# Moving the phase-ending LayerNorm from the first to the third lane of the next phase

## What was changed

`finish(s - 1)` stands on VectorE and on ScalarE. It moves from the end of lane 0 to the end of lane 2; on VectorE it also moves from ahead of `gates` to behind it. `add_sums(2 * s - 1)`, which completes `acc`, stays in lane 0.

```diff
+NORM_LANE = 2
...
                     gates(s, it)
-                    if it == 0 and s:
+                    if it == NORM_LANE and s:
                         finish(s - 1)
...
                     choose(s, it)
                     if it == 0 and s:
                         add_sums(2 * s - 1)
+                    gates(s, it)
+                    if it == NORM_LANE and s:
                         finish(s - 1)
-                    gates(s, it)
```

## What the kernel has to compute

```python
def layer_norm(x, g, b):
    mu = x.mean(-1, keepdims=True)
    var = jnp.square(x - mu).mean(-1, keepdims=True)
    return (x - mu) * lax.rsqrt(var + LN_EPS) * g + b

def peer_one_block(xb):                      # 128 tokens
    q = (xb @ w_q).reshape(128, 8, 2, 128)
    s = jnp.einsum('thpd,hpnd->thpn', q, sub_keys)
    sv, si = lax.top_k(s, 16)
    cand = sv[:, :, 0, :, None] + sv[:, :, 1, None, :]
    ...
    fs, fi = lax.top_k(cand, 16)
    experts = ...                            # rows of u and v, 128 per token
    g = jax.nn.softmax(fs, axis=-1)
    hid = jax.nn.gelu(jnp.einsum('td,thkd->thk', xb, u[experts]))
    return jnp.einsum('thk,thkd->td', g * hid, v[experts])

for l in range(2):
    h = layer_norm(ALPHA * h + token_mixers(h), ln1_g[l], ln1_b[l])
    h = layer_norm(ALPHA * h + peer_ffn(h), ln2_g[l], ln2_b[l])
```

## The kernel as it stood

| | |
|---|---|
| device time, median of 3 runs | 3745.74 us (3728.59 to 3745.81) |
| the profiled execution | 3711.84 us, span 3710.0 us |
| TensorE matmul busy | 2966.9 us (80%) |
| VectorE busy | 2502.7 us (67%) |
| GpSimd busy | 1829.6 us (49%) |
| ScalarE busy | 836.1 us (23%) |
| indirect DMA queue (expert rows) | 1073.84 MB, 72.5% of the 16 DMA engines' span |
| panel queue (weights) | 217.94 MB, 15.8% |
| mean DMA rate | 349 GB/s |

### Its profile

How to read it: one execution, slowest core, us unless ns; L and a number is a source line. 1 busy time by engine, 2 the same in 40 slices (tenths; PEclk the granted TensorE clock), 3 DMA queues, 4 the chain that set the end, 5 groups by cost and what they waited for, 6 DMA issues and landing times. The chain is left out here.

```text
span 3710.0 us, 32851 instructions
## 1 busy us (share of the span) xinstructions
PE 2966.9 (80%) x10272; PEld 1895.4 (51%) x10272; DVE 2502.7 (67%) x5301; ACT 836.1 (23%) x2378; POOL 1829.6 (49%) x1508
## 2 busy tenths in 40 slices
PE   8989677797798867776789868788689877777776
PEld 6678434366586534255477534257478533322222
DVE  1311566787777776788877876787877876664445
ACT  2310122222210122222210122222220022222222
POOL 0000134686566533476667534577666634445553
PEclk9889799998799989998789989999789889999999
DMA  4334499999799999999999989999889999899997
GB/s 155 108 91 154 161 410 389 389 385 391 283 358 409 385 366 381 398 386 409 351 360 409 409 344 381 402 378 395 331 306 409 409 359 379 345 406 421 421 422 329
DMA packets 281581, 1295.97 MB, mean 349 GB/s; under 512 B 31809, under 2 KB 32065, under 8 KB 211777
## 3 DMA queue, kind: packets, MB, share of 16 engines
q0 software_dynamic: 216576, 1073.84, 72.5%
q1 hardware_dynamic: 64256, 217.94, 15.8%
q10 hardware_dynamic: 576, 2.10, 0.1%
HBM read 1291.65 MB, written 2.10 MB: 349 GB/s over the span
## 5 line engine op out<-in xcount | busy, mean ns | idle before, releaser
L1150 DVE CUSTOM_DVE_ANT_0 ring<-ring,hp 128x1024 f32<-128x1024 f32 x1024 | 1237.1, 1221 | 539.1 <-DMA ring<-in_peer,eidx 538.5
L789 PE MATMUL bank<-ring,dg 128*128 128x512 f32 x2464 | 1150.5, 616 | 440.8 <-ACT dg L885 417.0
L1117 POOL DMA_INDIRECT ring<-in_peer,eidx x960 | 1161.5, 1210 | 573.8 <-issue 266.8
L1112 POOL DMA_INDIRECT ring<-in_peer,eidx x544 | 667.9, 1228 | 1273.7 <-PE bank L789 491.0
L789 PEld LDWEIGHTS bank<-ring,dg 128*128 128x128 f32 x2464 | 463.8, 196 | 1117.7 <-issue 1077.2
L555 PE MATMUL bank<-xt,panel 128*128 128x256 f32 x4096 | 935.1, 387 | 21.9 <-ACT xt L891 5.4
L555 PEld LDWEIGHTS bank<-xt,panel 128*128 128x128 f32 x4096 | 792.4, 195 | 144.5 <-issue 15.5
L1155 DVE SCALAR_TENSOR_TENSOR acc<-ring,wgt,acc 128x1024 f32<-128x1024 f32 x408 | 520.5, 1287 | 60.8 <-DMA ring<-in_peer,eidx 57.0
L869 ACT ACTIVATE ge<-hid 128x2 f32<-128x2 f32 x272 | 55.9, 205 | 880.2 <-DVE hid L1150 880.1
L885 ACT ACTIVATE dg<-cst,wgt 128x128 f32<-128x128 f32 x616 | 212.9, 394 | 90.9 <-DVE wgt L1144 57.7
L630 PE MATMUL bank<-dg,ex 128*128 128x128 f32 x640 | 103.2, 329 | 93.6 <-DVE dg L1407 44.8
(11 more groups left out here) (168 smaller groups left out, 2007.1 us busy)
## 6 DMA issues: line engine op xcount, KB each, us to landing
panel<-in_panels SPq DMA_DIRECT2D x368, 512.0 KB, 6.8
ring<-in_peer,eidx POOLq DMA_INDIRECT x1504, 12.1
work<-in_rel_bias SPq DMA_DIRECT2D x16, 512.0 KB, 7.0
gb<-in_ln_g SPq DMA_DIRECT2D x8, 512.0 KB, 7.4
gb<-in_ln_b SPq DMA_DIRECT2D x8, 512.0 KB, 10.4
panel<-in_keys SPq DMA_DIRECT2D x16, 256.0 KB, 6.1
work<-in_x SPq DMA_DIRECT2D x4, 512.0 KB, 4.4
out<-work ACTq DMA_DIRECT2D x4, 512.0 KB, 5.5
```

The costliest lines, as they stand in the source:

```text
L789: ins = mm(pa[t * 2 + half][:, :], dg[:, i % DIAGS, :], v_row[:, half * 512:(half + 1) * 512], start=(n == group[0]), stop=(n == group[-1]))
L1112: pool.indirect_dma_start(ring[:, slot:slot + 2, :].rearrange("p a b -> p (a b)"), None, t_in["peer"], bass.IndirectOffsetOnAxis(ap=eidx[: ...
L1117: pool.indirect_dma_start(ring[:, slot, :], None, one_row, bass.IndirectOffsetOnAxis(ap=eidx[:, which, t, c:c + 1], axis=0)).then_inc(row_ ...
L1150: v.tensor_tensor_reduce(row, row, hp[:, t, :], 1.0, 0.0, ALU.mult, ALU.add, hid[:, t, c:c + 1]).then_inc(used, 1)
```

## A guess before measuring

The prediction took DMA to bound the kernel where the change acts: 9.1 us lost less 3 us won, about 6 us in each of phases 1 to 3, some 18 us on 3745.7; forecast 3762 us, between 3735 and 3785.

## On the chip

The edit cost 0.56% of the run time.

| | before | after |
|---|---|---|
| device time, median | 3739.72 us (8 runs, 3728.59 to 3746.08) | 3760.3 us (8 runs, 3754.02 to 3765.72) |
| ratio | | 1.0056, 95% interval 1.0042 to 1.007 |
| the profiled execution | 3711.84 us | 3762.78 us |

The kernel became 20.6 us slower. The two profiled executions differ by 50.9 us, more than the medians, so the cause is read from single stretches and not from their spans.

What follows compares the result with a forecast made beforehand.

Steps and rivals of the forecast that it cites:

- the stretch is bound by DMA: Where the change acts, with work queued, the expert rows come at 424 GB/s with the DMA engines full.
- the norm is shown in full at its new place: At the end of lane 2 the buffer is used up, so the norm's 9.1 us all become idle DMA.
- about 3 us per phase come back where the norm stood: At the start of lane 1, without the norm, slots come free sooner and about 3 us are won.
- the sum is 6 us in each of three phases, 18 us: Phases 1 to 3 each lose 9.1 - 3 = about 6 us net, some 18 us in all.
- The time of 3762 us: Forecast for the whole kernel after the change, between 3735 and 3785 us; 3745.7 + 18 was put at about 3763.
- its chances: Whole kernel: faster by over 0.5% 0.05, within 0.5% 0.49, slower by over 0.5% 0.46.
- The rival, that later stretches take the pause up: Later stretches, held by TensorE in places, catch the pause up; only lane 1's 3 us gains remain: 3737 us; no own chance.
- The step that was incomplete: The queue runs dry only when the ring is full of unread rows, so VectorE's time without reading rows counts.

## Looking back

### Why the prediction was right

The main cause, outright: nothing in the lanes waits for the norm's result. Moved to the end of lane 2, the third lane, it makes a pause in VectorE's reading of expert rows 9.1 us longer, at a place where the ring of 16 slots that holds the fetched rows already ran dry, and the DMA, which bounds the lanes, idles for all of it. With the norm there the lane behind it, lane 3, takes 94.0 us instead of 84.9 (mean of phases 1 to 3), and 5.7 us of further norm work put there lengthen it by another 5.8 us, to 99.8.

- That the stretch is bound by DMA: right. Full stretches ran at about 424 GB/s, and lane 3 of phase 1 grew by 9.2 us where its DMA was idle for 8.9 us more. The Trainium skill ("DMA: Bandwidth & Descriptors", Where 436 GB/s comes from) gives 435 GB/s as the ceiling of the memory ports; the 424 GB/s here lie close below it. Its section Measured (HBM→SBUF, 128 partitions, SWDGE, issued from GpSimd) names about 358 GB/s per core when both cores of a pair stream; on this one running core the rows lie above that.
- That the norm is shown in full at its new place: right. GpSimd issues the row fetches, and its wait for a free slot went from 11.8 to 20.9 us, the DMA's loss from 5.5 to 14.4 us in phase 1, and lane 3 grew by 9.1 us. With the norm at the end of lane 1 instead, the time was 1.0049 of before, and lane 2 grew by 8.3 us: so it is nothing of lane 3 alone.
- That about 3 us per phase come back where the norm stood: right in kind, small in size. Lane 1 went from 106.8 to 103.0 us, 3.8 us. The 3 us were read from one stretch of 10 us, in which the DMA lost 2.7 us; the next one, at 400 GB/s, lost another 0.6 us, and how the remaining 0.5 us comes about was not looked into.
- That the sum is 6 us in each of three phases, 18 us: the lanes give 9.1 - 3.8 + 0.3 = 5.6 us per phase, 16.8 us in all. The timed difference is 20.6 us, with an interval of 15.7 to 26.2 us (0.42% and 0.70% of 3739.72), which holds both.
- The time of 3762 us against 3760.3 us is closer than its terms deserve. It was built on 3745.74 us for the kernel before, which over 8 runs is 3739.72, 6 us lower; the step of 16 us from that base was 4 us short, and the two errors cancel in part, which is luck. The forecast also stands 1.7 us under its own sum of 3745.7 + 18 without a reason. Of its chances the larger, 0.49, lay on a change within 0.5%, and 0.46 on slower by more; 1.0056 is the latter, though its interval begins at 1.0042.
- The rival, that later stretches take the pause up: nothing of it showed. Lane 2, which holds no norm in either kernel, took 95.1 and 95.4 us. Behind the lanes of phase 1 in the kernel before, from 1591 to 2145 us, the DMA share was 0.97, which leaves little to take a pause up. The timed difference of 20.6 us is no less than the 16.8 us of the lanes. Whether the mixer stages give or take a few us can't be told, as executions of the same code there scatter by more than 10 us.
- The step that was incomplete is what counts for the queue: the prediction took only how long VectorE goes without reading rows. It did no harm at a lane end, where the wait was read from rows. Used by itself it failed: with the norm in the middle of the last lane, where the ring held 17 us of work against a pause of 11.3 us, I expected no loss and a ratio of 0.997; the lane lost 5.9 us and the ratio was 1.002. The first missing term is the 8.2 us from the first row read again to the next fetch issued into a freed slot, by way of ScalarE and TensorE; 11.3 + 8.2 - 17 gives 2.5 us of the loss. The other 3 us or so went by between that issue and a full DMA. With the 8.2 us taken in, the norm cut into three pieces in the same lane was expected to lose nothing, and in the first two of the three phases lane 3 lost 0 and 1.3 us, at a ratio of 0.9978 (0.9961 to 0.9995). In the last phase lane 3 took 6.3 us more than before, but it also moved 36.2 MB instead of 33.6, and 2.6 MB at 424 GB/s are 6 us.
- The change also puts the norm behind the gates on VectorE, where it stood ahead of them. With only that done, and the norm left at the end of lane 0, the kernel took 0.9993 of before (0.9975 to 1.0011): no cost that can be measured.

### What to carry to other kernels

In a stretch that is bound by DMA, work off the critical path costs what it adds to a pause in freeing buffers, not its busy time: 9.1 us of norm cost about 3.8 us at one lane end, 9.1 at another, 5.9 in the middle of a lane, and next to nothing in three pieces. Compare the work queued in the ring with the pause, plus the time from the consumer's first read to the next fetch issued (8.2 us here), plus the time until that fetch moves data (some 2 us here, from 1562.29 to 1564); where a pause already outlasts it, every further microsecond is paid. Put such work where the buffer is being refilled anyway, or cut it into pieces shorter than the margin. Both pieces of advice rest on this one ring of eight items.

### What the runs showed of the hardware that I had not expected

- The chain behind a read row is long after a pause: 8.2 to 8.3 us until the next fetch is issued, some of it on a TensorE that had idled. It was the same after a short pause (8.3 us at the end of lane 2 in the kernel before, with 9.1 us without matmuls) as after a long one (8.3 us in the kernel after). After 18.2 us without matmuls in the kernel after, the granted clock was 0.50 in 1520 to 1530, which is 1.2 of 2.4 GHz, and 0.81 in the next stretch; with the norm in the middle of lane 3, after 8.2 us without matmuls, it was 0.75 and 0.91. The Trainium skill ("TensorE: Matmul & The Clock Gate", HAM oscillation — how this bites in real kernels) tells that a TensorE which waits for DMA comes back at the lower clock; the trace agrees. In all three places the granted clock was 0.50 while TensorE worked in this chain, but for the last microsecond in the middle of lane 3 (0.59), so how much of the 8.2 us the clock makes up wasn't separated.
- Over the same code, phase 0, the mixer and lane 0 of phase 1, seven executions took 1302.6 to 1318.1 us, 15.5 us apart, while the same lane of one kernel repeats from phase to phase within 2 us in most cases. In a profile of this kernel the span is a poor witness for a change of 20 us, and the length of a stretch a good one.
